# Earlier expert numbers and two more split buffers, with the two quarter blocks exchanged

## The diff under test

Blocks 4 and 5 change places in `ORDER`. The experts of the halves are computed from the running count of halves inside the routing chain (`halves_of`, signalled by `halves_known`), and SyncE issues the first two chunks of block 0 with them before it waits for `experts_in`; the halves' other loads use these registers too, the quarters' and the whole blocks' use `experts` as before. The rank products (first part of the old `rank_pe`) go ahead of the last two groups of token transposes. In the SwiGLU layers two split buffers of their own (`third`, `fourth`) hold tiles 2 and 3 of the first group; TensorE multiplies the first 256 tokens of tile 2 before it waits for the rest.

```diff
 STORED = BLOCKS - OWN
-ORDER = [0, 5, 1, 4, 2, 3] + list(range(SHARED, BLOCKS))
+ORDER = [0, 4, 1, 5, 2, 3] + list(range(SHARED, BLOCKS))
 QUAD_AT = [b for b in range(SHARED) if ORDER[b] >= PAIRS]
...
         experts = sb("experts", P, 2, BLOCKS, dt=I32)
+        halves_of = sb("halves_of", P, 2, 2 * PAIRS, dt=I32)
         source = sb("source", P, BLOCKS, dt=U32)
...
                  (at("extra_hi3", front + 4 * T, P, SLOT, dt=F32R), at("extra_lo3", big_at + 32 * T, P, SLOT, dt=F32R))]
+        third = [(at("third_hi0", front + 2 * T, P, SLOT, dt=F32R), at("third_lo0", front + 4 * T, P, SLOT, dt=F32R)),
+                 (at("third_hi1", lat_at, P, SLOT, dt=F32R), at("third_lo1", lat_at + 2 * T, P, SLOT, dt=F32R))]
+        fourth = [(at("fourth_hi0", front + 6 * T, P, SLOT, dt=F32R), at("fourth_lo0", front + 8 * T, P, SLOT, dt=F32R)),
+                  (at("fourth_hi1", lat_at + 4 * T, P, SLOT, dt=F32R), at("fourth_lo1", lat_at + 6 * T, P, SLOT, dt=F32R))]
         row = shared[:, 9, :]
...
         experts_in = sem("experts_in")
+        halves_known = sem("halves_known")
         late_in = sem("late_in")
...
+        def extra_split_act(e, c, b, slot):
+            e.wait_ge(w_full[b], c.of("group", 16, 16))
+            e.activation(slot[0][:, :], ring[:, b, :], ACT.Copy).then_inc(hi_done[b], 1)
+        def extra_split_dve(e, c, b, slot):
+            e.wait_ge(hi_done[b], c.of("group", 1, 1))
+            e.tensor_tensor(slot[1][:, :], ring[:, b, :], slot[0][:, :].bitcast(F32), ALU.subtract)\
+                .then_inc(slot_split[b], 1)
         def take_tiles(e, c, groups, split, width, take, start=True, end=True, loop=True):
...
-        def hidden_tiles(e, c, split, take, down, between=None):
-            def group(i, last, between=None):
+        def hidden_tiles(e, c, split, take, down, split_fourth, between=None):
+            def group(i, last, first=False, between=None):
                 for b in range(RING):
+                    if first and b == 0:
+                        split_fourth()
                     e.wait_ge(tile_done[b], c.of("group", 1, 2))
...
                         m.then_inc(bank_free[b], 1)
-                    if b < 2 or not last:
+                    if first:
+                        if b < 2:
+                            split(e, c, DT * P, b, 1)
+                    elif b < 2 or not last:
                         split(e, c, DT * P, (b + 2) % RING, b // 2)
...
-            group(0, False, between)
+            group(0, False, True, between)
             with c.loop(FT // 2 - 2, {"group": 1, "hidden": 2}) as i:
...
-        def mul_tiles(e, c, groups, halves):
+        def mul_extra(e, halves, b, slot, parts):
+            cols = slice(2 * P * parts[0], 2 * P * (parts[-1] + 1))
+            for k in range(DT):
+                hi, lo = (h[:, k * P:(k + 1) * P] for h in slot)
+                for lhs, rhs in ((hi, halves[0]), (hi, halves[1]), (lo, halves[0])):
+                    m = e.matmul(ps[:, b, cols], lhs, rhs[:, k, cols],
+                                 start=parts[0] == 0 and k == 0 and lhs is hi and rhs is halves[0],
+                                 stop=parts[-1] == 1 and k == DT - 1 and lhs is lo)
+            return m
+        def mul_tiles(e, c, groups, halves, third, fourth):
...
+            e.wait_ge(slot_split[2], c.of("group", 1, 2))
+            e.wait_ge(bank_free[2], c.of("group", 1, 1))
+            mul_extra(e, halves, 2, third, (0,))
             e.wait_ge(act_split, c.of("halves"))
...
                 mul_part(e, b, b, halves, 1).then_inc(tile_done[b], 1)
-            for b in range(2, RING):
-                tile(b)
+            mul_extra(e, halves, 2, third, (1,)).then_inc(tile_done[2], 1)
+            e.wait_ge(slot_split[3], c.of("group", 1, 2))
+            e.wait_ge(bank_free[3], c.of("group", 1, 1))
+            mul_extra(e, halves, 3, fourth, (0, 1)).then_inc(tile_done[3], 1)
             c.add("group")
...
             c.add("halves", DT)
-            for t in range(2):
+            for t in range(RING):
                 e.wait_ge(tile_done[t], base + 2)
...
             ahead_, spread = table[:, 41, :], table[:, 42, 0:1]
+            before_ = past[:, 0:4, :, :].rearrange("p k n j -> p (k n j)").rearrange("p (h n) -> p h n", n=2 * EXPERTS)
+            entry, entry_back = table[:, 42, 1:1 + 2 * PAIRS], table[:, 43, 0:2 * PAIRS]
             jumped = past[:, 0:2, :, :].rearrange("p k n j -> p (k n j)").rearrange("p (k q n) -> p k q n", k=2, n=EXPERTS)
...
+            n_halves = 2 * PAIRS
+            e.tensor_tensor(before_, upto_shared.rearrange("p k n -> p (k n)").unsqueeze(1).to_broadcast([P, n_halves, 2 * EXPERTS]),
+                            consts[:, C_IOTA:C_IOTA + n_halves].unsqueeze(2).to_broadcast([P, n_halves, 2 * EXPERTS]),
+                            ALU.is_le)
             e.tensor_scalar(spread, upto_shared[:, 0, EXPERTS - 1:EXPERTS], float(2 * PAIRS), -1.0, ALU.max, ALU.add)
...
             e.drain()
+            e.tensor_reduce(entry, before_, AX.X, ALU.add)
             e.tensor_scalar(far, upto_shared[:, 1, :], spread, float(QUARTER), ALU.add, ALU.mult)
...
             e.tensor_tensor(far, far, ahead_, ALU.min)
-            e.drain()
+            e.tensor_scalar(entry_back, entry, float(EXPERTS), -float(EXPERTS), ALU.is_ge, ALU.mult)
+            e.drain()
+            e.tensor_tensor(entry, entry, entry_back, ALU.add)
             e.tensor_tensor(rest_at_, far.unsqueeze(1).to_broadcast([P, 2, EXPERTS]), kinds[:, 2:5:2, :], ALU.mult)
             e.drain()
+            e.tensor_scalar(halves_of[:, 0, :], entry, float(EXPERTS - 1), None, ALU.min)
+            e.tensor_scalar(halves_of[:, 1, :], entry, 0.0, None, ALU.add).then_inc(halves_known, 1)
             e.scalar_tensor_tensor(halves_at, halves_at, float(PART), rest_at_, ALU.mult, ALU.max)
...
-        def tokens_pe(e, l):
+        def tokens_pe(e, c, l):
...
                     e.wait_ge(xt_out, l * (2 * QB) + n - 5)
+                if n == 6:
+                    ranks_pe(e, c)
                 for j in range(4):
...
-        def rank_pe(e, c, l):
+        def ranks_pe(e, c):
...
             m.then_inc(rank_full, 1)
+        def sources_pe(e, l):
             for n in range(2 * QB):
...
             turn(0, 1)
+            e.wait_ge(experts_in, l + 1)
+            settle(e)
             shared_firsts(0, begin)
...
+            def half_of(n):
+                now = e.value_load(halves_of[0:1, 0, n:n + 1], min_val=0, max_val=EXPERTS - 1)
+                held = e.value_load(halves_of[0:1, 1, n:n + 1], min_val=0, max_val=EXPERTS)
+                return now, held < EXPERTS
             def experts_of(b):
-                width = QUARTER if b in QUAD_AT else PART
-                return [expert_of(ORDER[b], lane) for lane in range(0, BLOCK, width)]
+                if b not in QUAD_AT:
+                    return [half_of(2 * ORDER[b] + part) for part in range(2)]
+                return [expert_of(ORDER[b], lane) for lane in range(0, BLOCK, QUARTER)]
...
-            def up_shared(n, at_, quads):
-                for p in range(4):
+            def up_shared(n, at_, quads, steps=range(4)):
+                for p in steps:
                     late_due(n + 2 * p, quads)
...
-            e.wait_ge(experts_in, l + 1)
+            e.wait_ge(halves_known, l + 1)
             settle(e)
...
             here = experts_of(0)
-            up_shared(0, here, quads)
+            up_shared(0, here, quads, range(1))
+            e.wait_ge(experts_in, l + 1)
+            settle(e)
+            up_shared(0, here, quads, range(1, 4))
             for b in range(SHARED - 1):
...
                 c.add("halves", DT)
-                mul_tiles(e, c, FT // 2, high)
+                mul_tiles(e, c, FT // 2, high, third[n // 2], fourth[n // 2])
                 seen = 2 + c.of("hidden")
...
                 attend_pe(e, c, stages[1 + l], lambda q: norm_route_pe(e, l, q), lambda: None)
-                tokens_pe(e, l)
-                rank_pe(e, c, l)
+                tokens_pe(e, c, l)
+                sources_pe(e, l)
                 experts_pe(e, l)
...
-            def ahead():
+            def ahead(slot):
                 for b in range(2):
                     split_act(e, c, DT * P, b, 0)
+                extra_split_act(e, c, 2, slot)
...
-                hidden_tiles(e, c, split_act, take, row_split_act)
+                hidden_tiles(e, c, split_act, take, row_split_act, lambda: extra_split_act(e, c, 3, fourth[n // 2]))
                 rows_act(e, c, DOWN, spare_ffn)
...
             mixer_act(e, c, col)
-            ahead()
+            ahead(third[0])
             norm_act(e, c, 0, high)
...
             out_act(e, c, stages[0], lambda j: small[:, 5:6])
-            ahead()
+            ahead(third[1])
             norm_act(e, c, 2, high)
...
-            def ahead():
+            def ahead(slot):
                 for b in range(2):
```

(8 more changed lines are left out.)

## The computation

```python
def swiglu(x, w_gate, w_up, w_down):
    return (jax.nn.silu(x @ w_gate) * (x @ w_up)) @ w_down
...
        x = layer_norm(DN_ALPHA * x + y, mix_ln_g[layer], mix_ln_b[layer])
        x = layer_norm(DN_ALPHA * x + swiglu(x, ffn_w_gate[layer], ffn_w_up[layer], ffn_w_down[layer]),
                       ffn_ln_g[layer], ffn_ln_b[layer])
...
    g_sel = jnp.argmax(g_logits, axis=-1)
    g_w = jnp.take_along_axis(jax.nn.softmax(g_logits, -1), g_sel[:, None], axis=-1)
...
    top_logit, top_idx = lax.top_k(e_in_group, TOP_K)
    gate = jax.nn.softmax(top_logit, -1) * g_w
    expert_id = (g_sel[:, None] * EXPERTS_PER_GROUP + top_idx).reshape(-1).astype(jnp.int32)
...
    def expert_block(args):
        xb, e = args
        h = jax.nn.silu(xb @ w1[e]) * (xb @ w3[e])
        return h @ w2[e]
...
    ys = ys * slot_gate[:, None].astype(ys.dtype)
    return jax.ops.segment_sum(ys, slot_tok, num_segments=n_tok + 1)[:n_tok]
```

## The kernel as it stood

| | before |
|---|---|
| median of 3 runs | 2849.25 us (2848.2 to 2856.9) |
| profiled execution | 2849.44 us, span 2846.6 us |
| granted TensorE clock, mean | 0.962 |
| TensorE busy | 2635.5 us (93%) |
| VectorE busy | 1457.9 us (51%) |
| ScalarE busy | 1049.7 us (37%) |
| weight queue | 398.54 MB, 37.6% of 16 engines' span |

### One profiled run, no edit

How to read it: one execution, slowest core, us unless ns; L and a number is a source line. 1 busy time by engine, 2 the same in 40 slices (tenths; PEclk the granted TensorE clock), 3 DMA queues, 4 the chain that set the end, 5 groups by cost and what they waited for, 6 DMA issues and landing times.

```text
span 2846.6 us, 35999 instructions
## 1 busy us (share of the span) xinstructions
PE 2635.5 (93%) x13642; PEld 1980.4 (70%) x13642; DVE 1457.9 (51%) x2109; ACT 1049.7 (37%) x1487; POOL 96.9 (3%) x102
## 2 busy tenths in 40 slices
PE   8999999989999999999999869899899998788898
PEld 6668888877778888886777753378667776632585
DVE  6766333267766333265535460179655345510597
ACT  4423222233443222243334251278333243421483
POOL 0000000000000000000000010011000000010011
PEclk9999999999999999999999879999999998799999
DMA  6222222323222222322221249999332212199995
GB/s 230 74 89 82 96 96 96 105 65 99 81 97 81 96 96 96 104 99 80 67 75 38 89 162 367 421 412 394 111 109 65 65 52 97 63 384 418 414 422 225
DMA packets 97206, 449.12 MB, mean 158 GB/s; under 512 B 12880, under 2 KB 13264, under 8 KB 68656
## 3 DMA queue, kind: packets, MB, share of 16 engines
q1 hardware_dynamic: 84544, 398.54, 37.6%
q0 software_dynamic: 12528, 48.76, 4.6%
HBM read 491.10 MB, written 24.64 MB: 181 GB/s over the span
## 4 chain that ended last, share of the span: by engine, by line
PE 77%; DVE 9%; DMA 5%; ACT 3%; issue 3%; DVEq 2%; SPq 1%; ACTq 0%; POOLq 0%
PE ps L1173 12%; PE ps L691 12%; PE ps L692 11%; PE ps L693 11%; PE ps L2619 8%; PE ps L2609 7%; DMA at_raw<-w_up 3%; PE ps L1612 2%; PE ps L1676 2%; PE ps L1620 1%; PE ps L822 1%; PE ps L2572 1%; PE ps L2590 1%; DVE at_conv L997 1%; DMA at_xs<-xs_d,sb_source 1%
## 5 line engine op out<-in xcount | busy, mean ns | idle before, releaser
L691 PE MATMUL ps<-at_xh_hi,at_w_hi 128*128 128x512 f32 (+1 forms) x784 | 310.3, 396 | 14.9 <-DVE at_xh_lo L1293 12.3
L692 PE MATMUL ps<-at_xh_lo,at_w_hi 128*128 128x512 f32 (+1 forms) x784 | 303.9, 388 | 0.0
L693 PE MATMUL ps<-at_xh_hi,at_w_lo 128*128 128x512 f32 (+1 forms) x784 | 303.1, 387 | 0.0
L691 PE MATMUL ps<-at_high_hi,at_w_hi 128*128 128x512 f32 (+1 forms) x736 | 281.4, 382 | 7.8 <-DVE at_high_lo L1293 7.6
L692 PE MATMUL ps<-at_high_lo,at_w_hi 128*128 128x512 f32 (+1 forms) x736 | 280.8, 381 | 0.0
L693 PE MATMUL ps<-at_high_hi,at_w_lo 128*128 128x512 f32 (+1 forms) x736 | 280.7, 381 | 0.0
L2818 DVE TENSOR_TENSOR at_e_lo<-at_raw,at_e_hi 128x2048 fp32r<-128x2048 f32 x96 | 219.2, 2291 | 58.8 <-ACT at_e_hi L2728 58.7
L2609 PE MATMUL ps<-at_raw,at_xs_full 128*64 128x512 f32 (+1 forms) x768 | 180.4, 616 | 33.2 <-issue 16.8
L2728 ACT ACTIVATE at_e_hi<-at_raw 128x2048 fp32r<-128x2048 f32 x96 | 184.4, 1920 | 64.6 <-DMA at_raw<-w_up 35.3
L691 PEld LDWEIGHTS ps<-at_xh_hi,at_w_hi 128*128 128x128 f32 x784 | 154.8, 197 | 49.4 <-issue 20.2
L638 DVE TENSOR_TENSOR at_w_lo<-at_ring,at_w_hi 128x1024 fp32r<-128x1024 f32 x88 | 107.3, 1222 | 157.5 <-ACT at_w_hi L634 157.5
(11 more groups left out here) (449 smaller groups left out, 4909.6 us busy)
## 6 DMA issues: line engine op xcount, KB each, us to landing
at_raw<-w_up SPq DMA_DIRECT2D x160, 1024.0 KB
at_raw<-w_down SPq DMA_DIRECT2D x80, 1024.0 KB
at_ring<-w_job SPq DMA_DIRECT2D x92, 512.0 KB, 3.5
at_late<-w_up SPq DMA_DIRECT2D x24, 1024.0 KB
at_ring<-w_gate SPq DMA_DIRECT2D x44, 512.0 KB, 3.4
at_ring<-w_up SPq DMA_DIRECT2D x44, 512.0 KB, 3.4
at_ring<-w_down SPq DMA_DIRECT2D x40, 512.0 KB, 3.4
at_ring<-w_out SPq DMA_DIRECT2D x32, 512.0 KB, 3.5
```

Source lines behind the costliest of these rows:

```text
L691: e.matmul(out_, hi, rhs_hi, start=start, stop=False)
L692: e.matmul(out_, hi, rhs_lo, start=False, stop=False)
L693: return e.matmul(out_, lo, rhs_hi, start=False, stop=stop)
```

## Expected

The prediction took the load of expert weights to bound the routed layers' shared blocks. It summed 5 us from the SwiGLU layers and 11 us from the routed layers to 16 us, 2849 - 16 = 2833 us, range 2821 to 2844.

## On the chip

The edit saved 0.53% of the run time.

| | before | after |
|---|---|---|
| median | 2849.25 us, 3 runs; 2852.69 us, 6 runs (2848.2 to 2856.9) | 2836.88 us, 6 runs (2830.05 to 2840.08) |
| ratio, 95% interval | | 0.9947 (0.9934 to 0.9960) |
| profiled execution | 2849.44 us, span 2846.6 us | 2836.30 us, span 2834.4 us |
| granted TensorE clock, mean | 0.962 | 0.964 |
| weight queue | 398.54 MB | 398.54 MB |

The ratio stands for (1 - 0.9947) x 2849.25 = 15.1 us, with 11.4 to 18.8 as its interval. It is more than the two medians of the first row differ by with 3 runs of the kernel before (12.4 us) and about what they differ by with 6 (15.8 us). One execution differs from the next by several us, so small terms are read from stages of the traces as well as from medians.

A forecast was written before the change was run, and what follows sets the result against it.

The forecast's parts named there:

- the sum: Whole kernel: 5 us from the SwiGLU layers plus 11 us from the routed layers, 16 us in all.
- the routed term: Two routed layers: an earlier expert weight stream saves 5.5 us per layer, 11 us in all.
- SwiGLU starts, counted at 2.5 us each: Two SwiGLU layers: half a third tile fills TensorE's wait for normalised input; at most 3.3 us each, 5 us in all.
- Routed layers, counted at 5.5 us each: Two routed layers: weights issued earlier, stream gains about 8 us, TensorE 5.5 us per layer, 11 us in all.
- What starts that stream earlier moves the whole layer: Routed layers' shared blocks: expert weight loads are the bound, so a stream gaining about 8 us shifts the layer.
- at most its 6.0 us: Second routed layer's start: TensorE, tokens ready, waits 6.0 us for the first weights; its gain cannot exceed that.
- the later wait for gathered tokens: Second routed layer: the next wait, put at 9.4 us for gathered tokens, moves along with the earlier start.
- the feared case: Routed layer: the fuller block, met too early, adds a wait of the 19.9 us kind; about 2853 us, slower 0.03.
- The exchanged blocks, counted at 0: Routed layers: fuller quarter block loads second instead of fourth; the 19.9 us weight wait shrinks or moves earlier, 0 us gained.

## Looking back

### Why the sum was right and two of its terms were not

The change made the kernel 15.1 us faster (11.4 to 18.8) by two gains: TensorE's waits at the two SwiGLU starts are filled with work, and the weight stream of the two routed layers starts earlier. The two SwiGLU starts are 8.7 us shorter in the trace (8.6 with the split buffers alone); in the runs the buffers alone measured 4.3 us (-0.3 to 8.5). The routed part alone, without the split buffers, measured 6.6 us (3.1 to 9.7). In the runs the two add up to 10.9 us, 4.2 short of the whole change, which the intervals allow, so it is not shown that the gains are independent.

- **The sum.** The prediction gave 16 us, 5 from the SwiGLU starts and 11 from the routed layers. The total came out at 15.1. With 8.7 us from the trace and 6.6 from the run, errors of 3.7 and -4.4 us largely cancel, and that the total fits is luck. By the runs alone (4.3 and 6.6) only the routed term is shown to be off.
- **SwiGLU starts, counted at 2.5 us each.** The mechanism was right: the half tile fits into the wait, which fell from 3.27 to 0.42 us at the first start. The size was off in the trace: 4.5 and 4.2 us. The step that failed is that a change which removes no work gains at most the 3.3 us of the wait: in the kernel before, the wait was followed by matmuls that start every 0.21 instead of 0.12 us, with a granted clock of 0.89 over 15 us. With the wait filled it is 1.00, worth 1.7 us on top of the 3.27 - 0.42 = 2.85. The Trainium skill, "TensorE: Matmul & The Clock Gate", Part 1, says that a monitor gives the array 1.2 or 2.4 GHz by how busy it has been; the trace agrees, with 0.21 against 0.12 us. How much of the 8.7 us reaches the median stays open, since the interval with the buffers alone ends at 8.5.
- **Routed layers, counted at 5.5 us each.** The mechanism was right, the size was not: 6.6 us for both. That the weight stream starts about 8 us earlier came true (18 us after the routing product, TensorE's last product before the tokens are gathered, it was 3.2 MiB ahead, by estimate 8 us at 415 GB/s), and the 6.0 us wait for the first weights went. The step that failed is "What starts that stream earlier moves the whole layer". After its first eight chunks SyncE waited 11.9 us, against 2.3 us before, for buffers that GpSimd clears only behind the second token gather, and the DMA engines, 0.90 busy there before, were 0.83 busy. Nine us on, the lead had shrunk to 0.8 MiB, and in the traces the two routed layers became 2.4 and 3.0 us shorter, not the 8 us by which the stream started earlier. With the memsets moved ahead of GpSimd's wait for turned tokens the share rose to 1.01 and the routed layers were 8.5 and 8.3 us shorter than before. That kernel took 2826.47 us, ratio to before 0.9928 (0.9910 to 0.9946), 5.4 us beyond the change; the two intervals overlap, so it is the trace that shows the cause. With the first chunks issued as late as before, the gain was 9.4 us (5.4 to 13.4), so the early issue is worth about 5.7, and the routed layers were only 0.3 us shorter than before in sum.
- **Tokens.** The prediction said that TensorE gains at most its 6.0 us, as tokens still need the sources, and that the later wait for gathered tokens moves along. It missed that the early stream slows the first gather: GpSimd idled 6.39 us between the first and the second gather before, 11.23 us after the change, 6.48 us with the first chunks late again. TensorE's waits of 5.75 us for tokens and 5.98 us for weights became one of 10.59 us for tokens, so the first expert matmul came only 1.1 us earlier behind the routing product. The Trainium skill, "DMA: Bandwidth & Descriptors", section on queues, rings and completion order, says that a DMA engine takes turns between the queues that have work; these waits fit that.
- **Loads read as waits.** The prediction took 9.4 us for tokens and 19.9 us for weights in the kernel before as waits of TensorE. They are the times of loads from start to landing; TensorE idled 1.2 and 2.6 us at their ends. So the feared case, one more wait of 20 us in a layer, was priced by a load at whose end TensorE waited 2.6 us.
- **The exchanged blocks, counted at 0.** Alone they gave 2.3 us (-1.1 to 5.4); undone in the kernel after, 3.4 us were missing, inside both intervals, while in that trace the routed layers were 3.2 us shorter than with the exchange. So 0 stands, and a gain of 2 to 3 us is not excluded. In the chain that ended last the longest load of weights moved from 89 to 38 us behind the routing product of the second routed layer and grew from 19.9 to 29.2 us, but TensorE waited 2.4 us for it, no longer than before.

### What to carry to other kernels

A stream that is the bound is moved only as far as its buffers let it run: after starting it earlier, look at the next thing its issuing engine waits for, here a memset behind a gather. A wait of TensorE costs more than its length when the clock falls behind it, so fill it with work and count the slower matmuls as well. A load in the chain that ended last is not a wait of its own length: read the wait from the idle time of the engine that uses the data. A total that comes out right does not confirm its terms; test each part alone.

### What was new about the hardware

A gather of 128 token rows let the next step go 6.4 us after its issue with the weight stream starting behind it, and 11.2 us with the stream already running. An idle stretch of 3.27 us was followed by matmuls on 256 columns that started every 0.21 us instead of 0.12. Executions of one and the same kernel spread over 16 us (the kernel before: 2840.83 to 2857.25 in 29 runs). From behind the second SwiGLU start to the first token gather, where only some vector work of the routing was added, the traces of before and after differ by 4.8 us, and by 10 us in their time at half clock, which would cost about 5 by estimate.
